# Up projection blocks: weight forms as sums, three of four made by adding DMA transfers

**Profile.** The page is one execution under the profiler, slowest core; times in us unless marked ns, Lnnn a source line. Parts: engine busy times, 40 slices in busy tenths (PEclk is TensorE's granted clock), DMA queues, the critical chain, the costliest instruction groups (busy, mean ns, idle before and its releaser), DMA issues.

```text
span 875.0 us, 12759 instructions
## 1 busy us (share of the span) xinstructions
PE 869.9 (99%) x4780; PEld 757.3 (87%) x4780; DVE 658.0 (75%) x929; ACT 464.8 (53%) x659; POOL 9.2 (1%) x15
## 2 busy tenths in 40 slices
PE   9999999999999999999999999999999999999998
PEld 7798898898898889999888889999998888998887
DVE  7897796796796886775556879999999966654744
ACT  7875766766765744434347644555444433422631
POOL 1200000000000000000000000000000000000000
PEclk9999999999999999999999999999999999999999
DMA  7233233233232233225432223222233314322241
GB/s 285 85 115 115 73 110 109 72 105 111 72 103 89 61 107 110 97 85 201 139 97 91 88 73 116 100 97 97 97 103 122 100 52 153 109 78 86 91 151 67
DMA packets 29840, 92.09 MB, mean 105 GB/s; under 512 B 4160, under 2 KB 5456, under 8 KB 29664
## 3 DMA queue, kind: packets, MB, share of 16 engines
q1 hardware_dynamic: 28496, 87.70, 31.2%
q10 hardware_dynamic: 1072, 3.67, 1.3%
q0 software_dynamic: 224, 0.06, 0.0%
HBM read 84.34 MB, written 2.10 MB: 99 GB/s over the span
## 4 chain that ended last, share of the span: by engine, by line
PE 98%; DVE 1%; DMA 0%; ACT 0%; issue 0%; DVEq 0%
PE dense L570 23%; PE dense L572 23%; PE dense L571 23%; PE aty L571 4%; PE aty L572 4%; PE aty L570 4%; PE z L572 4%; PE z L571 4%; PE z L570 4%; PE z L643 2%; PE aty L676 1%; PE aty L693 1%; PE aty L691 1%; DMA gain<-in_g_mix 0%; DVE fs L1715 0%; PE z L631 0%
## 5 line engine op out<-in xcount | busy, mean ns | idle before, releaser
L570 PE MATMUL dense<-hi,w_hi 128*128 128x512 f32 (+1 forms) x828 | 322.9, 390 | 0.2 <-DVE lo L1718 0.2
L571 PE MATMUL dense<-lo,w_hi 128*128 128x512 f32 (+1 forms) x828 | 320.2, 387 | 0.0
L572 PE MATMUL dense<-hi,w_lo 128*128 128x512 f32 (+1 forms) x828 | 320.0, 386 | 0.0
L1715 DVE TENSOR_TENSOR w_lo<-w_f,w_hi 128x1024 fp32r<-128x1024 f32 (+3 forms) x145 | 162.6, 1124 | 61.0 <-ACT w_hi L1057 56.8
L572 PEld LDWEIGHTS dense<-hi,w_lo 128*128 128x128 f32 x828 | 155.5, 188 | 31.8
L570 PEld LDWEIGHTS dense<-hi,w_hi 128*128 128x128 f32 x828 | 155.7, 188 | 31.2 <-issue 1.2
L571 PEld LDWEIGHTS dense<-lo,w_hi 128*128 128x128 f32 x828 | 155.8, 188 | 29.5 <-issue 0.2
L1057 ACT CAST w_hi<-w_f 128x1024 fp32r<-128x1024 f32 (+3 forms) x100 | 96.4, 965 | 69.6 <-PE dense L572 57.0
L1715 DVE TENSOR_TENSOR fs<-fs 128x512 f32<-128x512 f32 (+3 forms) x166 | 117.1, 712 | 5.6
L1042 ACT ACTIVATE fs<-fs 128x512 f32<-128x512 f32 (+2 forms) x85 | 59.7, 706 | 27.1 <-DVE fs L1715 14.2
L572 PE MATMUL z<-hi,w_lo 128*128 128x256 f32 x260 | 73.6, 283 | 0.0
(11 more groups left out here) (160 smaller groups left out, 1126.4 us busy)
## 6 DMA issues: line engine op xcount, KB each, us to landing
w_f<-in_w_in SPq DMA_DIRECT2D x52, 512.0 KB, 3.4
w_f<-in_w_up SPq DMA_DIRECT2D x44, 512.0 KB, 3.3
w_f<-in_w_down SPq DMA_DIRECT2D x16, 512.0 KB, 3.6
w_f<-in_w_b SPq DMA_DIRECT2D x8, 512.0 KB, 3.3
w_f<-in_w_out SPq DMA_DIRECT2D x8, 512.0 KB, 3.5
w_f<-in_w_pg SPq DMA_DIRECT2D x8, 512.0 KB, 3.4
w_f<-in_w_down SPq DMA_DIRECT2D x8, 384.0 KB, 3.5
fs<-in_xT SPq DMA_DIRECT2D x4, 512.0 KB, 6.0
```

The costliest lines, as they stand in the source:

```text
L570: mm(out, w1, x1, start=start, stop=False, skip_group_check=skip)
L571: mm(out, w1, x0, start=False, stop=False, skip_group_check=skip)
L572: return mm(out, w0, x1, start=False, stop=stop, skip_group_check=skip)
L1715: return nc.vector.tensor_tensor(out, a, b, op).then_inc(done, 1)
```

**Starting point.**

| | before |
|---|---|
| time, median of 3 runs | 876.78 us (876.77 to 876.91) |
| profiled execution, first to last instruction | 875.0 us |
| TensorE matmul (PE) busy | 869.9 us, 99% |
| VectorE (DVE) busy | 658.0 us, 75% |
| ScalarE (ACT) busy | 464.8 us, 53% |
| GpSimd (POOL) busy | 9.2 us, 1% |
| one round of block and plain step | 20.98 us, VectorE busy 19.09 us of it |
| granted TensorE clock | 1.00 throughout |

**Computes.**

```python
h = rmsnorm(x, g_ffn)
up = h @ w_up
a, u = up[..., :D_FF], up[..., D_FF:]
a = causal_depthwise_conv(a, conv_w, conv_b)
x = x + (jax.nn.gelu(a) * u) @ w_down
```

**Change tried.** The sign of the second output row of each block is turned, so that the forms of the weights become sums: form 1 is a21 + a22, form 3 a11 + a21, form 2 a11 + a21 + a22, and form 4 a12 + form 2. GpSimd makes forms 1, 2 and 3 with DMA transfers from HBM, of which the later ones add to what lies in SBUF; form 1 is made in place in the weight ring, on top of the loaded chunk. VectorE makes form 4 alone. The forms of h and the combination of the products get the other sign.

```diff
+            def up_sums(n):
+                i, u = GATE_PAIRS + n, 2 * UP_BLOCKS[n]
+                c = UP0 + u
+                whole, sum2, sum3 = w_f[(c + 1) % RING], weight_form(2, i), weight_form(3, i)
+                a11, a21, a22 = w_up[u, :, 0:4, :], w_up[u + 1, :, 0:4, :], w_up[u + 1, :, 4:8, :]
+                if n == 0:
+                    pool.wait_ge(s_utlo, 8)
+                pool.wait_ge(s_form, 5 * i)
+                pool.dma_start(sum2, a11).then_inc(s_sum2, 16)
+                pool.dma_start(sum3, a11).then_inc(s_sum3, 16)
+                pool.wait_ge(s_sum2, 48 * n + 16)
+                pool.dma_start(sum2, a21, accum_op=ALU.add).then_inc(s_sum2, 16)
+                pool.wait_ge(s_wdma[(c + 1) % RING], 16 * ((c + 1) // RING + 1))
+                pool.dma_start(whole[:, 0:4, :], a22, accum_op=ALU.add).then_inc(s_sum1, 16)
+                pool.wait_ge(s_sum3, 32 * n + 16)
+                pool.dma_start(sum3, a21, accum_op=ALU.add).then_inc(s_sum3, 16)
+                pool.wait_ge(s_sum2, 48 * n + 32)
+                pool.dma_start(sum2, a22, accum_op=ALU.add).then_inc(s_sum2, 16)
...
+            def high_sum(n, form, r):
+                act.wait_ge((s_sum1, s_sum2, s_sum3)[form - 1], 16 * (1, 3, 2)[form - 1] * (n + 1))
+                nc.scalar.copy(w_hi[r][:, 0:4, :], up_source(form, GATE_PAIRS + n, r2)).then_inc(s_shi, 1)
...
# ScalarE, up_entry
-                first_forms(i, c)
+                act.wait_ge(s_used, c - 1)
+                high_sum(n, 1, r2)
+                high_last_quarter(c + 1)
                 act.wait_ge(s_used, c)
-                high_weight_form(i, 2, 3, r3, 0)
+                high_sum(n, 2, r3)
                 act.wait_ge(s_prod, 7 * i + 1)
                 nc.scalar.copy(up_copy(0), region(1)).then_inc(s_usnap, 1)
-                high_weight_form(i, 4, 4, r1, 0)
+                high_weight_form(i, 4, 1, r1, 0)
...
-                high_weight_form(i, 3, 2, r2, 0)
+                high_sum(n, 3, r2)
...
+            def up_sum(n, c):
+                i, r1 = GATE_PAIRS + n, c % RING
+                dve.wait_ge(s_sum2, 48 * (n + 1))
+                tt(weight_form(4, i), w_f[r1][:, 4:8, :], weight_form(2, i), ALU.add, s_ssum)
...
# VectorE, up_entry
-                weight_sums(i, c)
                 low_g(f - 1)
-                low_weight_form(i, 1, 1, r2, 0)
+                low_weight_form(i, 1, 1, r2, 0, up_source(1, i, r2))
+                up_sum(n, c)
                 low_last_quarter(c + 1)
...
# combination
-                tt(a_pad[:, 2 + HALF:], region(3), up_copy(0), ALU.add, s_ucomb)
+                tt(a_pad[:, 2 + HALF:], up_copy(0), region(3), ALU.subtract, s_ucomb)
```

More of the change, by code:

```diff
@@ L178, in build @@
         s_usnap, s_ucomb = sem("s_usnap"), sem("s_ucomb")
+        s_sum1, s_sum2, s_sum3 = sem("s_sum1"), sem("s_sum2"), sem("s_sum3")
         s_gsum, s_gthi, s_gtlo, s_dx = sem("s_gsum"), sem("s_gthi"), sem("s_gtlo"), sem("s_dx")
@@ L359, in up_copy, with sums_before, up_source @@
             return fs[:, A_USNAP, half * HALF:(half + 1) * HALF]
+        def sums_before(i):
+            ups = len(UP_BLOCKS)
+            return 4 * min(i, GATE_PAIRS) + min(max(i - GATE_PAIRS, 0), ups) + 4 * max(i - DOWN_I, 0)
+        def up_source(n, i, r2):
+            return w_f[r2][:, 0:4, :] if n == 1 else weight_form(n, i)
         def two_halves(row):
@@ L561, in _ @@
                 nc.gpsimd.tensor_tensor(x, x, fs[:, A_RS, :], ALU.mult).then_inc(s_hf, 1)
+            def up_sums(n):
[16 more added lines that the diff above has]
+                pool.dma_start(sum2, a22, accum_op=ALU.add).then_inc(s_sum2, 16)
+            for n in range(len(UP_BLOCKS)):
+                up_sums(n)
         @block.tensor
@@ L1408, in high_weight_form @@
             def high_weight_form(i, n, count, r, k0):
-                act.wait_ge(s_ssum, 4 * i + count)
+                act.wait_ge(s_ssum, sums_before(i) + count)
                 nc.scalar.copy(w_hi[r][:, k0:k0 + 4, :], weight_form(n, i)).then_inc(s_shi, 1)
+            def high_sum(n, form, r):
+                act.wait_ge((s_sum1, s_sum2, s_sum3)[form - 1], 16 * (1, 3, 2)[form - 1] * (n + 1))
+                nc.scalar.copy(w_hi[r][:, 0:4, :], up_source(form, GATE_PAIRS + n, r)).then_inc(s_shi, 1)
             def high_last_quarter(c):
@@ L2149, in weight_sums, with low_weight_form @@
                 tt(weight_form(3, i), a11, a21, ALU.subtract, s_ssum)
-                dve.wait_ge(s_ssum, 4 * i + 1)
+                dve.wait_ge(s_ssum, sums_before(i) + 1)
                 tt(weight_form(2, i), weight_form(1, i), a11, ALU.subtract, s_ssum)
-                dve.wait_ge(s_ssum, 4 * i + 3)
+                dve.wait_ge(s_ssum, sums_before(i) + 3)
                 tt(weight_form(4, i), a12, weight_form(2, i), ALU.subtract, s_ssum)
-            def low_weight_form(i, n, count, r, k0):
+            def low_weight_form(i, n, count, r, k0, source=None):
                 dve.wait_ge(s_shi, 4 * i + count)
-                tt(w_lo[r][:, k0:k0 + 4, :], weight_form(n, i), w_hi[r][:, k0:k0 + 4, :], ALU.subtract, s_form)
+                whole = weight_form(n, i) if source is None else source
+                tt(w_lo[r][:, k0:k0 + 4, :], whole, w_hi[r][:, k0:k0 + 4, :], ALU.subtract, s_form)
+            def up_sum(n, c):
+                i, r1 = GATE_PAIRS + n, c % RING
+                dve.wait_ge(s_sum2, 48 * (n + 1))
+                tt(weight_form(4, i), w_f[r1][:, 4:8, :], weight_form(2, i), ALU.add, s_ssum)
             def low_last_quarter(c):
@@ L2351, in value_block @@
                 dve.wait_ge(s_prod, 7 * i + 7)
-                tt(u[:, 0:HALF], region(3), up_copy(0), ALU.add, s_ucomb)
+                tt(u[:, 0:HALF], region(3), up_copy(0), ALU.subtract, s_ucomb)
                 dve.wait_ge(s_usnap, 2 * n + 2)
                 dve.wait_ge(s_ucomb, 6 * n + 4)
-                tt(u[:, HALF:SEQ], u[:, 0:HALF], up_copy(1), ALU.add, s_ucomb)
+                tt(u[:, HALF:SEQ], u[:, 0:HALF], up_copy(1), ALU.subtract, s_ucomb)
                 dve.wait_ge(s_ucomb, 6 * n + 5)
@@ L2418, in up_round, with h_form @@
                     up_step(f)
-            def h_form(row, x, y, wholes, done):
+            def h_form(row, x, y, wholes, done, op=ALU.subtract):
                 if wholes:
@@ L2424, in h_form @@
                     dve.wait_ge(s_usum, done)
-                tt(fs[:, row, :], fs[:, x, :], fs[:, y, :], ALU.subtract, s_usum)
+                tt(fs[:, row, :], fs[:, x, :], fs[:, y, :], op, s_usum)
             def low_uform(n, part, row, done):
@@ L2438, in first_forms_of_h @@
             def first_forms_of_h():
-                h_form(14, 17, 14, 3, 0)
-                h_form(17, 15, 17, 0, 1)
-                h_form(15, 15, 14, 0, 2)
+                h_form(14, 14, 17, 3, 0)
+                h_form(17, 17, 15, 0, 1)
+                h_form(15, 15, 14, 0, 2, ALU.add)
             def second_lows():
@@ L2453, in fourth_lows @@
                 low_uform(3, 1, 13, 6)
-            up_step(1, first_forms_of_h, lambda: h_form(9, 13, 9, 5, 0))
+            up_step(1, first_forms_of_h, lambda: h_form(9, 9, 13, 5, 0))
             up_step(2, second_lows, third_lows)
             h_form(14, 14, 15, 6, 0)
-            h_form(13, 17, 13, 7, 0)
-            h_form(17, 17, 9, 0, 6)
+            h_form(13, 13, 17, 7, 0)
+            h_form(17, 17, 9, 0, 6, ALU.add)
             up_step(3, fourth_lows, lambda: h_form(9, 9, 17, 8, 0))
```

**Effect.** Change in run time: +0.20%.

The kernel with the change takes 878.73 us (median of 16 runs, 878.12 to 879.47) against 876.88 us for the kernel before, run beside it (16 runs, 876.77 to 877.47): a ratio of 1.0020, interval 1.0013 to 1.0027. It is 1.85 us slower, and its runs scatter over 1.35 us where those of the kernel before scatter over 0.70.

A forecast was written before the change was run, and what follows sets the result against it. The prediction took TensorE to set the end, with no matmul added or removed. To 876.8 us it added a 0.8 us wait for form 2's three hops in the first block: 877.6 us, range 876.6 to 882.0.

The forecast's parts named there:

- nothing could be gained: Whole kernel: TensorE sets the end, so taking some 14 us of sums from VectorE over seven blocks shortens nothing.
- the first block would wait for form 2: First block: three hops take 12.0 us against 11.2 us available before ScalarE's conversion, a wait of 0.8 us.
- The sum: Whole kernel: 876.8 us plus a first-block wait of 0.8 us gives 877.6 us, at 4.0 us a hop.
- The price of a hop: Form 2's chain: each of three dependent transfers takes 4.0 us, adding included, 12.0 us together.
- the rival: First block: hops of 5.5 us make 16.5 us, waiting 5.3 us, 882 us; slower by over 0.2% had chance 0.47.
- the later blocks would wait for nothing: Later blocks: the chain may start at 524.88 for a block at 541.2; 16 us, enough for hops to 5.6 us.
- the bound of 0.2%: Whole kernel's time change: within 0.2% chance 0.50, slower by over 0.2% 0.47, faster by over 0.2% 0.03.

**Why the prediction came out as it did.**

The main cause of the slowdown is the first block: form 2 comes through a chain of three transfers that may start only when the rows they overwrite are free, and TensorE waits for the last of them. In the trace the chain takes from 511.5 to 523.5 us and costs TensorE 0.98 us; with one wait altered so that it starts 6.7 us earlier, the trace shows no loss in that block, the time fell from 878.73 to 877.42 us and the median span from 876.4 to 875.1 us. Of the 1.85 us, the first block is about 1.3.

That nothing could be gained, because TensorE waits for nothing in these blocks, was right: VectorE's busy time fell from 658.0 to 645.6 us and the span did not fall. With the forms of all seven blocks made by VectorE, the turned sign in place, the kernel took 877.19 us against 877.00, so the sign costs nothing that can be told from zero.

That the first block would wait for form 2 at ScalarE's copy of region 1, which the third product needs, was right, and so was the size of the wait nearly: 0.8 us were forecast, and the trace has the third product 0.89 us late and the block 0.98 us longer. The sum took 4.0 us a hop; the three hops took 3.4, 4.1 and 4.6 us with their issue, 12.0 us in all as forecast. They began 0.3 us after VectorE's last low half (511.48 against 511.18), a step that the sum had at nothing. Form 1, which the sum left out, made the second product 0.34 us late, but by the trace this adds nothing, since the third product waited longer for form 2. By the medians of the spans the block costs 1.2 to 1.3 us; the trace is that of one run, and the difference to its 0.98 us is not settled.

The price of a hop was met by luck in part. In the six later blocks the same three hops took 16.0 to 17.1 us, 5.3 to 5.7 us a hop, and with the chain started earlier those of the first block took 13.5 us. So the price of the rival, 5.5 us a hop and 882 us, is the one that the later blocks show; it cost nothing there.

That the later blocks would wait for nothing was right in outcome, but with hardly any of the room that was forecast. The forecast gave the chain 16 us up to the start of the block and said that this is enough for hops of up to 5.6 us, which make 16.8 us; it left out the time up to the third product. In the second block the hops took 16.9 us (5.6 each), and the copy of region 1 ended 0.2 us before TensorE needed it. The Trainium skill, page "DMA: Bandwidth & Descriptors", section "Anatomy of one DMA — SWDGE (gpsimd) path", fits 2.0 us plus the bytes over 436 GB/s for one transfer issued by GpSimd. By that fit 256 KB would take 2.6 us, an estimate. The trace does not agree for these: the plain copies of form 2 landed in 2.9 to 4.9 us and its last, adding hop in 4.6 to 7.6 us, with other transfers in flight.

The step that failed is the sum's claim that the wait in the first block is all there is to pay. 0.47 us of the loss lies outside the span, between what the trace records and what is timed (2.31 us against 1.84). The kernel before with 42 idle 4 KB transfers on GpSimd's queue has 2.30 us there, with no change in its span. So the forecast of 877.6 us came out 1.1 us low: 0.4 to 0.5 us for the block's wait, 0.5 us for this, and 0.1 us for the time before, which was 876.88 us in these runs. The range to 882.0 us held the time. The ratio of 1.0020 (1.0013 to 1.0027) cannot be told from the bound of 0.2%, on whose two sides the forecast had put nearly the same chance.

**What to carry to other kernels.**

Taking work off an engine that nobody waits for gains nothing, and moving it onto a chain of dependent transfers puts latency where there was none: ask of the first use, where the chain has the least room, when it may start and when its result is needed. Price a hop by what it takes beside the other transfers, not by one that lands alone: the same three hops took 12.0 us in one block and up to 17.1 in others. When two results come late, ask which one the consumer waits for last, since the other costs nothing. A wait that guards several rows at once can be split: waiting only until the two rows really overwritten had been read gave back 1.3 us with one number.

**What the runs showed of the hardware.**

- A 256 KB transfer on GpSimd's queue that adds into SBUF landed 3.7 to 7.6 us after its issue (a plain copy: 2.9 to 5.0 us). The 512 KB loads of the same weights on SyncE's queue kept their median of 3.3 us.
- Kernels with more transfers on GpSimd's queue took more time that no span shows: 1.84 us outside the span with none added, 1.83 us with the forms by VectorE, 2.06 us with 36, 2.30 to 2.32 us with 42, whether these move 4 KB or 256 KB. It did not grow evenly with the count. Why, and whether it is the transfers or GpSimd's longer program, was not tried.
- The spread of the changed kernel's runs (spans of 875.8 to 877.2 us) shrinks to 875.0 to 875.6 us once the chain starts earlier, about that of the kernel before (875.0 to 875.8). It looks as if a wait for a transfer also brings that transfer's scatter into the time; the landings of other runs were not recorded, so this is not shown.
